# Attention stage: the two heads of a pair side by side in the array, and a compact masked bias

**Trace summary.** The page is one execution under the profiler, slowest core; times in us unless marked ns, Lnnn a source line. Parts: engine busy times, 40 slices in busy tenths (PEclk is TensorE's granted clock), DMA queues, the critical chain, the costliest instruction groups (busy, mean ns, idle before and its releaser), DMA issues. The chain is left out here.

```text
span 1969.9 us, 32066 instructions
## 1 busy us (share of the span) xinstructions
PE 1841.5 (93%) x11464; PEld 1491.9 (76%) x11464; DVE 1125.6 (57%) x2243; ACT 781.8 (40%) x1268; POOL 943.2 (48%) x729
## 2 busy tenths in 40 slices
PE   7979879998999999688999899999999999999996
PEld 6867735553899898688999787787787787787784
DVE  3652776323576999999343545544545545555553
ACT  5333322323433334344444444444444444444442
POOL 3473522000567779100000666676666666666662
PEclk9989855579999999799999999999999999999998
DMA  4211250000555436355777899999999999999995
GB/s 174 97 54 54 26 193 1 0 0 22 173 175 166 153 121 200 98 222 201 263 229 230 289 362 338 329 330 333 343 331 331 336 326 334 344 331 329 338 314 187
DMA packets 166004, 427.22 MB, mean 217 GB/s; under 512 B 23456, under 2 KB 74400, under 8 KB 165280
## 3 DMA queue, kind: packets, MB, share of 16 engines
q1 hardware_dynamic: 118992, 273.20, 41.6%
q0 software_dynamic: 45056, 134.38, 19.0%
q10 hardware_dynamic: 1872, 18.56, 2.3%
HBM read 390.02 MB, written 36.04 MB: 216 GB/s over the span
## 5 line engine op out<-in xcount | busy, mean ns | idle before, releaser
L1726 POOL DMA_INDIRECT rows<-in_peer_v,row_i x256 | 263.6, 1030 | 216.1 <-PE psum L1922 147.7
L1717 POOL DMA_INDIRECT spot<-acts_first,spot_i x256 | 299.9, 1172 | 82.5 <-issue 77.4
L1895 PE MATMUL psum<-h2hi,u_hi 128*128 128x256 f32 x1024 | 293.7, 287 | 8.8 <-DVE u_lo L1788 8.8
L1895 PE MATMUL psum<-h2lo,u_hi 128*128 128x256 f32 x1024 | 290.5, 284 | 0.0
L1895 PE MATMUL psum<-h2hi,u_lo 128*128 128x256 f32 x1024 | 289.8, 283 | 0.0
L1895 PEld LDWEIGHTS psum<-h2hi,u_hi 128*128 128x128 f32 x1024 | 195.2, 191 | 63.2 <-DVE u_lo L1788 31.6
L1905 PE MATMUL psum<-v_hi,w_lo 128*128 128x512 f32 x512 | 202.7, 396 | 0.0
L1905 PE MATMUL psum<-v_lo,w_hi 128*128 128x512 f32 x512 | 202.1, 395 | 0.0
L1905 PE MATMUL psum<-v_hi,w_hi 128*128 128x512 f32 x512 | 201.9, 394 | 0.0
L1788 DVE TENSOR_TENSOR u_lo<-u_raw,u_hi 128x1024 fp32r<-128x1024 f32 x128 | 158.4, 1238 | 71.3 <-ACT u_hi L1741 71.3
L1799 DVE TENSOR_TENSOR wgt<-gel,g_in 128x256 f32<-128x256 f32 x128 | 54.8, 428 | 245.6 <-ACT gel L1751 245.5
(11 more groups left out here) (242 smaller groups left out, 4068.2 us busy)
## 6 DMA issues: line engine op xcount, KB each, us to landing
u_raw<-in_peer_u SPq DMA_DIRECT2D x256, 512.0 KB, 4.5
v_raw<-in_peer_v SPq DMA_DIRECT2D x128, 512.0 KB, 7.1
acts_first<-gel SPq DMA_DIRECT2D x128, 128.0 KB, 2.0
gates<-chunk ACTq DMA_DIRECT2D x4, 4096.0 KB, 12.2
g_in<-gates SPq DMA_DIRECT2D x64, 256.0 KB, 2.9
wring<-in_w_in SPq DMA_DIRECT2D x24, 512.0 KB, 3.6
wq_raw<-in_w_query SPq DMA_DIRECT2D x16, 512.0 KB, 5.7
w_out<-in_w_out SPq DMA_DIRECT2D x1, 4096.0 KB, 18.9
```

The source lines that it names most:

```text
L1717: pool.indirect_dma_start(spot[:, t:t + 1], None, spots, bass.IndirectOffsetOnAxis(ap=spot_i[:, t:t + 1], axis=0)).then_inc(s_spot, 16)
L1726: pool.indirect_dma_start(rows[:, slot, :], None, values, bass.IndirectOffsetOnAxis(ap=row_i[:, t:t + 1], axis=0)).then_inc(s_rows[slot], 16)
L1895: last = pe.matmul(psum[:, ACTS + s % 2, 0:DENSE], a[:, s % 2, k, :], b[:, k, GATHERED:T], start=(k == 0 and a is u_hi and b is h2hi), sto ...
```

**Starting point.**

| what | value |
|---|---|
| time, median of 3 runs | 1971.58 us (1970.45 to 1972.11) |
| the profiled execution: its own time, its span | 1971.71 us, 1969.9 us |
| PE (TensorE matmul) busy over the span | 1841.5 us, 93% |
| DVE (VectorE), ACT (ScalarE), POOL (GpSimd) busy | 1125.6, 781.8, 943.2 us |
| the attention's units in the trace | about 266 to 414 us |
| its output projection | about 414 to 480 us |

**Computes.**

```python
# 8 heads of 64, tokens on an 8 x 64 grid; each query sees 8 rows x 16 columns
s = jnp.einsum('bqhd,brqjhd->bhqrj', qr, kw) * scale + bias[None].astype(qr.dtype)
p = jax.nn.softmax(s.reshape(B, H, GRID_W, wr * wc).astype(jnp.float32), axis=-1)
...
return jnp.einsum('bhqrj,brqjhd->bqhd', p, vw)

# 4 more heads of 64, each of 512 queries over 256 memory tokens
s = jnp.einsum('bthd,bmhd->bhtm', qh, mk) * (MEM_HEAD_DIM ** -0.5)
p = jax.nn.softmax(s.astype(jnp.float32), axis=-1).astype(mv.dtype)
return jnp.einsum('bhtm,bmhd->bthd', p, mv).reshape(B, T, MEM_WIDTH)
```

**Change tried.** Units are numbered so that the two sides of one query tile follow each other. TensorE issues two scores (side 0 in array rows 0 to 63, side 1 in rows 64 to 127), then two units' transposes, then the value products of two units, in which the sides alternate key tile by key tile (side 0 writes PSUM partitions 0 to 63, side 1 writes 64 to 127). PSUM banks for scores go from three to four, for transposed probabilities from three to two; the SBUF slots of probabilities go from five to six. The masked bias holds one copy for the two middle tiles and only the used 256 columns of each edge tile, in four slots and not two; it is made by three instructions per head. `s_pv` now counts pairs of units.

```diff
-    S_SLOTS, T_SLOTS, T_LAG, V_LAG = 5, 4, 4, 6
+    S_SLOTS, T_SLOTS, T_LAG, V_LAG = 6, 4, 4, 6
+    B_SLOTS = 4
+    MID, EDGE = MAXK, 2 * P
...
-        bm = sb("bias_masked", [P, 2, NT, MAXK])
+        bm = sb("bias_masked", [P, B_SLOTS, MID + 2 * EDGE])
...
-            pair, side, g = u // (2 * NT), (u // NT) % 2, u % NT
+            pair, g, side = u // (2 * NT), (u // 2) % NT, u % 2
...
+        def masked_of(h, g):
+
+            start, of = {0: (MID, slice(P, MAXK)), NT - 1: (MID + EDGE, slice(0, EDGE))}.get(g, (0, slice(0, MAXK)))
+            return bm[:, h % B_SLOTS, start:start + of.stop - of.start], of
+
         def masked_bias(eng, h):
-            eng.tensor_tensor(bm[:, h % 2, :, :], wmask[:], bias[:, h, :].unsqueeze(1).to_broadcast([P, NT, MAXK]),
-                              ALU.add).then_inc(s_bm, 1)
+            for g in (1, 0, NT - 1):
+                to, of = masked_of(h, g)
+                last = eng.tensor_tensor(to, wmask[:, g, of], bias[:, h, of], ALU.add)
+            last.then_inc(s_bm, 1)
...
             for h in range(2, NA_HEADS):
-                pool.wait_ge(s_scaled, NT * (h - 1))
+                if h >= B_SLOTS:
+                    pool.wait_ge(s_scaled, 2 * NT * ((h - B_SLOTS) // 2) + 2 * (NT - 1) + h % 2 + 1)
                 masked_bias(pool, h)
...
-                if u >= 3:
-                    pe.wait_ge(s_scaled, u - 2)
+                if u >= 4:
+                    pe.wait_ge(s_scaled, u - 3)
...
-                pe.matmul(psum[:, u % 3, 0:w], q, k, start=True, stop=True).then_inc(s_score, 1)
+                pe.matmul(psum[:, u % 4, 0:w], q, k, start=True, stop=True).then_inc(s_score, 1)
...
-                if u >= 3:
-                    pe.wait_ge(s_probT, u - 2)
+                if u >= 2:
+                    pe.wait_ge(s_probT, u - 1)
...
-            def values(u):
-                pair, side, g, keys = unit(u)
-                pe.wait_ge(s_probT, u + 1)
...
+            def values(c):
+
+                pair, _, g, keys = unit(2 * c)
+                pe.wait_ge(s_probT, 2 * c + 2)
...
                 for j, kt in enumerate(keys):
...
+                    for side in range(2):
...
+                        last = pe.matmul(psum[rows(side), 6 + pair % 2, g * P:(g + 1) * P], v,
+                                         probT[:, (2 * c + side) % T_SLOTS, j * P:(j + 1) * P],
+                                         start=(j == 0), stop=(j == len(keys) - 1))
                 last.then_inc(s_pv, 1)
...
-            for u in range(UNITS + V_LAG):
-                if u < UNITS:
-                    scores(u)
-                if T_LAG <= u < UNITS + T_LAG:
-                    turn(u - T_LAG)
-                if u >= V_LAG:
-                    values(u - V_LAG)
+            for c in range((UNITS + V_LAG) // 2):
+                if 2 * c < UNITS:
+                    scores(2 * c)
+                    scores(2 * c + 1)
+                if T_LAG <= 2 * c < UNITS + T_LAG:
+                    turn(2 * c - T_LAG)
+                    turn(2 * c - T_LAG + 1)
+                if 2 * c >= V_LAG:
+                    values(c - V_LAG // 2)
```

More of the change, by code:

```diff
@@ L900, in move_probT @@
                 if u >= T_SLOTS:
-                    act.wait_ge(s_pv, u - T_SLOTS + 1)
-                act.copy(probT[:, u % T_SLOTS, 0:w], psum[:, 3 + u % 3, 0:w]).then_inc(s_probT, 1)
+                    act.wait_ge(s_pv, (u - T_SLOTS) // 2 + 1)
+                act.copy(probT[:, u % T_SLOTS, 0:w], psum[:, 4 + u % 2, 0:w]).then_inc(s_probT, 1)
             def normalise(u):
@@ L942, in scaled_max @@
                     dve.wait_ge(s_bm, h + 1)
-                    off = (keys[0] - g + 1) * P
-                    dve.scalar_tensor_tensor(dst, psum[:, u % 3, 0:w], SCALE, bm[:, h % 2, g, off:off + w],
+                    dve.scalar_tensor_tensor(dst, psum[:, u % 4, 0:w], SCALE, masked_of(h, g)[0],
                                              ALU.mult, ALU.add).then_inc(s_scaled, 1)
                 else:
-                    dve.tensor_scalar(dst, psum[:, u % 3, 0:w], SCALE, None, ALU.mult).then_inc(s_scaled, 1)
+                    dve.tensor_scalar(dst, psum[:, u % 4, 0:w], SCALE, None, ALU.mult).then_inc(s_scaled, 1)
                 dve.wait_ge(s_scaled, u + 1)
@@ L961, in move_out @@
             def move_out(pair):
-                dve.wait_ge(s_pv, 2 * NT * (pair + 1))
+                dve.wait_ge(s_pv, NT * (pair + 1))
                 src = psum[:, 6 + pair % 2, :]
@@ L1012, in turn @@
                 for j in range(len(unit(u)[3])):
-                    last = pe.transpose(psum[:, 3 + u % 3, j * P:(j + 1) * P], prob[:, u % S_SLOTS, j * P:(j + 1) * P], ident[:])
+                    last = pe.transpose(psum[:, 4 + u % 2, j * P:(j + 1) * P], prob[:, u % S_SLOTS, j * P:(j + 1) * P], ident[:])
                 last.then_inc(s_turned, 1)
-            def values(u):
-                pair, side, g, keys = unit(u)
-                pe.wait_ge(s_probT, u + 1)
-                if u % (2 * NT) == 0 and pair >= 2:
+            def values(c):
+                pair, _, g, keys = unit(2 * c)
+                pe.wait_ge(s_probT, 2 * c + 2)
+                if c % NT == 0 and pair >= 2:
@@ L1020, in values @@
                     pe.wait_ge(s_out, pair - 1)
                 for j, kt in enumerate(keys):
[L1022 to L1029, removed]
@@ L1030, in values @@
-                last.then_inc(s_pv, 1)
-            for u in range(UNITS + V_LAG):
-                if u < UNITS:
-                    scores(u)
-                if T_LAG <= u < UNITS + T_LAG:
-                    turn(u - T_LAG)
-                if u >= V_LAG:
-                    values(u - V_LAG)
+                    for side in range(2):
+                        if pair < PAIRS_NA:
+                            h = 2 * pair + side
+                            v = nav[:, kt, h * HD:(h + 1) * HD]
+                        else:
+                            h = 2 * (pair - PAIRS_NA) + side
+                            v = mv[:, kt, h * HD:(h + 1) * HD]
+                        last = pe.matmul(psum[rows(side), 6 + pair % 2, g * P:(g + 1) * P], v,
+                                         probT[:, (2 * c + side) % T_SLOTS, j * P:(j + 1) * P],
+                                         start=(j == 0), stop=(j == len(keys) - 1))
```

**Predicted.** TensorE at 1.2 GHz was taken to bound the attention stage; 15 us from scores, 10 from value products and 5 from fewer changes of kind sum to 30 us, 1942 us; predicted 1940 us, between 1902 and 1969.

**Outcome.** Change in run time: -2.9%.

The changed kernel takes 1916.69 us (median of 10 runs, 1913.41 to 1918.97) against 1972.14 us for the kernel before (10 runs beside it): a ratio of 0.9708, 95% interval 0.9687 to 0.973. The profiled execution of the changed kernel took 1911.95 us, its span is 1910.2 us.

What follows compares the result with a forecast made beforehand.

Steps and rivals of the forecast that it cites:

- That TensorE binds the stage and everything else has room: Stage of the 48 attention units, 266 to 414 us: TensorE busy 142.11 of 148 us, VectorE 81.70, ScalarE 49.55.
- That a denser array may be granted 2.4 GHz, one in four, with VectorE then binding and 1912 us: Attention stage: clock rises from 1.2 GHz, VectorE's 82 us bind, gain about 60 us, kernel 1912 us; chance one in four.
- That of the four instructions of a pair of scores only two overlap, 15 us: Attention scores, 62 us in all: only the second and third instructions of a pair overlap, saving a quarter, 15 us.
- That value products gain 10 us, for fear of weight loads that share the rows: Attention value products, 55 us: overlap saves at most 22 us, taken as 10 us because weight loads may hinder it.
- That half as many changes between kinds of product save 5 us: TensorE in the attention stage: half as many changes between kinds of product may save 5 us.
- That the compact bias only takes GpSimd work off the path: Attention bias: nothing in the stage waits for it for long, so compacting it only takes GpSimd work off the path.
- That two banks for transposed probabilities may hold TensorE up: Attention transposes: TensorE waits for ScalarE's copy; with no overlap gained, 0.4 us lost in each of 24 pairs, 1981 us.
- That nearly all of the stage's gain reaches the end: After the attention stage: a PE chain follows, so nearly all of the 30 us should reach the end, 1942 us.

**Why the prediction was right in direction and range, and short by nearly half on the size.**

**Main cause.** The 48 attention units were bound by TensorE at 1.2 GHz. Two scores side by side fill all 128 rows of the array, and with that the granted clock went from 0.50 to 1.00, while at the same time the pairs took less of TensorE's time. The stage, from the first score to the first product of the output projection, fell from 155.7 to 85.9 us, to where VectorE (busy 28.24 of 30 us once the clock is up) and then ScalarE (17.21 of the next 20 us) set the pace. With only the scores side by side the kernel took 1913.5 us and the stage 85.1 us, as with the whole change (1916.7 us and 85.9 us).

Each of the two effects was measured without the other. The base is the changed kernel's order, banks and bias with nothing side by side: clock 0.50, the stage 153.6 us, and the kernel's time no different from before (ratio 1.0006, interval 0.9974 to 1.0037). Overlap without the clock: with only the value products side by side the clock stayed at 0.50 and the stage took 128.7 us, 25 us less than this base and 27 us less than before. Clock without overlap: with the base's products widened to the full array (the attention output is then not the reference's) the stage took 82.6 us and the kernel 1910.8 us. So the clock by itself is worth 71 us of the stage, and the changed kernel, which has the overlap too, is no faster: the two are substitutes. That VectorE is the reason is read from its busy time, 28.55 and 28.24 of the same 30 us with and without 7 us more of TensorE work beside it; no run made VectorE faster in the changed kernel to test it.

**That TensorE binds the stage and everything else has room.** Right. It was busy 142 of 148 us with VectorE at 82, and the stage shrank with either remedy for TensorE.

**That a denser array may be granted 2.4 GHz, one in four, with VectorE then binding and 1912 us.** This was the case that came, and the chance was too small. That the kernel's time met 1912 us within 5 us is in part luck: the 82 us taken for VectorE hold 16 us in which GpSimd held it up, which the compact bias removed, so that VectorE had 65 us of work, and the stage still took 86 us, since its first 20 us ran at clock 0.50 and ScalarE and TensorE set the pace of its end. What the rows gave for this case: in the kernel before, the stretch from 300 to 340 us has TensorE busy 40.00 of 40 us at clock 0.50, with scores and value products that fill half of the array,

```profile
300.00:340.00 40.00, 40.00 (x116) 21.69 (x115) 26.22 (x50) 11.53 (x36) 10.12 (x4) 0.50 0.00 1
```

and the projection behind it, with full ones, has 0.96. Widening the scores of the old kernel to all rows, and nothing else, brought 1.00 in that stretch and 1927 us. The Trainium skill ("TensorE: Matmul & The Clock Gate", section "What's actually happening") says that "activity releases the throttle"; here the busy share that the profile shows was not what told: it was 40.00 of 40 us at clock 0.50 in the kernel before, and 34.75 of 40 us at 1.00 with the scores widened.

**That of the four instructions of a pair of scores only two overlap, 15 us.** Wrong, mis-sized by half. At 1.2 GHz four took 1.15 us start to start, as two did before, so that all overlap. That makes 31 of 62 us, an estimate from this piece, since no run had paired scores at 0.50 throughout.

**That value products gain 10 us, for fear of weight loads that share the rows.** Mis-sized. Twelve instructions took 1.48 us against six in 1.47 us before: 27 of 55 us. The stage with only these side by side took 128.7 us, 27 us less than before and 25 us less than with nothing side by side in the same arrangement. The Trainium skill ("TensorE: Matmul & The Clock Gate", section "Part 3: Packing small matmuls — row/col tiling") says that a weight load overlaps running products only where the row group differs. The value products of both sides use all 128 rows and lie in different columns, and no delay by their loads shows in the 1.48 us; the measurement decides.

**That half as many changes between kinds of product save 5 us.** Borne out by one piece only: in the changed kernel six transposes took 1.47 us start to start at 1.2 GHz, where three took 0.83 us before. The 0.19 us less in each of 24 pairs would be 4.6 us, an estimate; no run isolates it.

**That the compact bias only takes GpSimd work off the path.** Wrong as soon as the clock is up. The old bias held VectorE up, as two rows of the kernel before show (start, length, engine, line):

```profile
299.55 3.43 POOL L861 TENSOR_TENSOR bias_masked<-wmask,wring 128x1536 f32<-128x1536 f32 x1 [9.75 <-DVE prob L944]
...
300.02 3.17 DVE L958 TENSOR_SCALAR prob<-prob,inv 128x384 f32<-128x384 f32 x1
```

A normalisation that takes 0.42 us elsewhere in the stage started beside a GpSimd instruction and ended with it, after 3.17 us. Six of the 16 of 384 columns did so, each at one of GpSimd's additions; over the stage the 16 took 23.2 us before and 7.4 us after. While TensorE bound the stage this cost nothing. With the clock up it did: with full-array products the stage took 94.6 us in the old arrangement and 82.6 us in the new one. That pair also differs in order and banks, so that the bias alone isn't shown to bring the 12 us; but VectorE's busy time in the stage fell by 15.5 us, from 80.4 to 64.9, and the 15.8 us of these normalisations account for it. The Trainium skill ("SBUF — State Buffer", section "SBUF: two separate sides") says that VectorE, in its modes that use two ports, and GpSimd share a port pair as "an exclusive lock, not a bandwidth split"; the trace agrees, with the end of the one at 302.98 us and of the other at 303.19 us.

**That two banks for transposed probabilities may hold TensorE up.** Such waits came. The changed kernel's waits from 264 to 350 us (engine, line, waited for, total, times, longest):

```profile
ACT prob L904 <- DVE nmax L958: 30.4, 40, 5.5
PEld psum L1022 <- DVE prob L967: 19.7, 17, 2.6
PE psum L1022 <- ACT probT L912: 18.0, 21, 1.9
```

TensorE's transposes waited 18.0 us for ScalarE's copies and their weight loads 19.7 us for VectorE's probabilities, and ScalarE itself waited 30.4 us for VectorE's maxima. They didn't keep the gain away, for TensorE had room. They may have cost a little: with the same two banks but nothing side by side and full-array products the waits for copies were 5.3 us and the stage 3.3 us shorter, with only the scores side by side 5.1 us and 0.8 us shorter. The changed kernel's clock also fell once near the end, to 0.50 from 346 to 348 us, and the full-array one's didn't. Whether a third bank would shorten the stage wasn't tried.

**That nearly all of the stage's gain reaches the end.** Only in part in the profiled executions. A later stage that the change doesn't touch, the gates with expert products, took 290.3 us against 278.6 us. Its first 120 us in the kernel before, in the changed one and in the one with only scores side by side, each with busy times of PE, PEld, DVE, ACT, POOL, then clock, DMA share, GB/s:

```profile
812.90:932.90 120.00, 102.61 (x836) 99.46 (x837) 114.70 (x271) 54.13 (x89) 0.00 (x0) 0.98 0.54 196
```

```profile
741.00:861.00 120.00, 101.07 (x758) 99.65 (x759) 103.70 (x251) 47.39 (x80) 0.00 (x0) 0.89 0.50 184
```

```profile
742.40:862.40 120.00, 102.03 (x836) 98.97 (x837) 114.47 (x271) 54.07 (x89) 0.00 (x0) 0.98 0.54 196
```

With the same program there, TensorE got through 758 instructions and not 836, at clock 0.89 and not 0.98. Eight profiled kernels show two forms of this stage, four with 278 and four with 290 to 291 us, and nothing between. The kernel with only the scores side by side had the short form in its profile, so neither the higher clock in the attention nor the earlier start forces the long one. What picks the form stays open. It is a part of the changed kernel's time: the 72.4 us by which its first projection product came earlier had become 59.7 us at the end of the span.

In sum, the forecast of 1940 us had overlap of 25 us and 5 us for fewer changes of kind at an unchanged clock. The step that fell short is the overlap: at 1.2 GHz it was worth about 58 us (31 + 27, an estimate from the pieces above) and not 25. The clock, which the forecast left where it was, was worth 71 us by itself. The pace of VectorE and then ScalarE kept the two together at 70 us, and in the profiled executions 12 us went back later; between the medians of ten runs each the gain is 55 us.

**What to carry to other kernels.**

When TensorE is busy without a gap and the granted clock is still 0.50, look at how much of the array the products fill: pairing or widening them can bring the other level, as it did here, and that was worth more (71 us) than the time that overlap saves at the lower one (about 58 us, an estimate). Then ask which engine binds once TensorE's time halves, since two remedies for the same bottleneck don't add, and costs that were hidden on the next engine (here a normalisation held up for 3 us by GpSimd) become real.

**What the runs showed of the hardware.**

- A TensorE busy for 40.00 of 40 us had the clock at 0.50 with scores on 64 rows, whether value products were paired (full columns) or not. With scores on all rows, paired or widened, it had 1.00 from 300 to 340 us, also where value products kept 64 columns (busy 34.75 of 40 us there).
- Float32 products in different row halves, and in different column halves, overlapped fully, although each is two instructions in order: four in 1.15 us, twelve in 1.48 us, at 1.2 GHz.
- A VectorE instruction with one SBUF input and a scalar, 0.42 us alone, took 3.17 us beside a GpSimd addition of 3.43 us.
